# A recurrence's chunk products cut into bank halves, and its neighbour stages taken into the programs beside it

## The chip, the cores and the metric

The kernel runs on the eight NeuronCores of one Trainium2 chip. Each core computes one of eight batch rows with the same program; nothing passes between them. The metric is the device time in microseconds of the slowest core. Each core has five engines that run their own instruction lists in order and meet through semaphores: PE (TensorE) multiplies matrices into the accumulators in PSUM (eight banks of 512 float32 columns), DVE (VectorE) and ACT (ScalarE) work elementwise on PSUM and SBUF, POOL (GpSimd) works on SBUF alone, and SP (SyncE) issues transfers. POOL also issues the transfers that convert float32 weights to bf16.

## The reference

Two decoder layers on x of 2048 tokens by 1024 channels per core. Each layer is x += norm(mixer(norm(x))), then x += norm(FFN(norm(x))), where norm is an RMS norm over channels with a gain. Layer 0's mixer is an RWKV-7 recurrence of 16 heads of 64, layer 1's is a sliding-window attention. The part that matters here, cut from the reference:

```
h = rms_norm(x, norm_g[0, 0])                    # first norm
xx = shift(h) - h
r, k, v = [(h + xx * mu[i]) @ w_rkv[.] ...]      # mixes, then projections
w, a, g  from low-rank products of h and shift(h)
S = S * d_t + (S a_t) b_t + v_t k_t ;  y_t = S r_t        # per head
y = group_norm(y) * gn_g + gn_b + bonus ; z = y * g
x = x + rms_norm(z @ w_o, norm_g[0, 1])          # output projection
x = x + rms_norm(conv_ffn(rms_norm(x, norm_g[0, 2])), norm_g[0, 3])
```

The kernel computes the recurrence in chunks of 64 tokens: in a chunk, the inverse of a triangular 64 by 64 matrix replaces the step-by-step update.

## The kernel before, in words

The program is a row of blocks. Within a block each engine has its own list; at its end all engines meet. The blocks are `setup` (constants), `prenorm` (first norm), `lora_weights` (low-rank weights), `rwkv` (the recurrence), an empty block that clears semaphores, `rwkv_out` (output projection and its norm) and `tail` (both feed-forwards and the attention). Tokens go in four groups (tg) of 512.

`prenorm` loads x, squares it on ACT, sums over channels with a matmul by ones, takes Sqrt on ACT and a reciprocal on DVE, and scales on DVE into `hT` (bf16). After that `lora_weights` loads the low-rank weights with POOL and multiplies them by the token-mix factors.

`rwkv` works in slots. A unit is two heads (128 channels) by 512 tokens; there are 32. Slot u does three things side by side, interleaved by a list written out by hand for each engine: it projects unit v = u+1 (`logits`, `key`, `receptance`, `value`, `gate` on PE, `rates`, `decays` on ACT, `scan`, `key_scale`, `receptance`, `bonus` on DVE, `products` on POOL), it builds the chunk matrices and the inverse of unit u, and it runs four steps of the chain over chunks for older units (`step_w`, `step_u`, `step_s`, `step_y`). For unit u, PE writes the products of eight chunks into the two banks `AB`: first the b matrices (`matrices_b`, which also writes a second product to bank `BC`), which DVE masks into `ab`; then the k matrices into the same two banks, masked into `ak`; then five powers of the triangular matrix (`power`, copied out by ACT in `powers`), each from the copy of the last. So `AB` passes seven times from PE to a reader and back in a slot. The inverse grows beside it in `BC` (`inverse` on PE, `factor` on DVE). At every eighth unit DVE forms the mixed inputs of the next 512 tokens (`mixed`).

POOL's list in a slot is: weights of unit u+2, `one`, `variance`, `output`, `step_s`, `products`, two `step_s`, `chunk_decay`, `step_s`. DVE's is: `matrices_b`, `variance`, `matrices_k`, `scan`, `key`, `normalise`, `step_s`, then `factor`, `key_norm` and the rest.

`rwkv_out` loads the 2 MB of `w_o_rwkv` and x again once the recurrence is over (x's place is used by the recurrence), and then for each group of 512 tokens projects (64 matmuls), copies on DVE, squares on ACT, takes root and reciprocal, multiplies on POOL and adds to x on DVE. `tail` begins with the norm ahead of the first feed-forward for the two first groups, then `up` projects 44 blocks of 128 channels in pairs of banks; ACT's `bias`, DVE's `conv` and POOL's `gated` follow each.

The lines of the profile: 160 x load, 189 squares of the first norm, 211 its scaling, 282 to 294 low-rank weights, 799 mixes, 406 projections, 511 and 865 b matrices on PE and mask of the k matrices on DVE, 539 powers on PE, 733 and 735 their copies on ACT, 739 `step_w` on ACT, 834 `key_scale`, 854 `bonus`, 883 and 887 `step_s` on DVE, 947 to 956 `products`, 983 and 988 `output` on POOL, 750 and 751 `output` on ACT, 1029 load of w_o_rwkv, 237 its projection, 255 and 273 update and norm, 1549 scaling ahead of the first feed-forward, 1174 `up`, 1406 `bias`, 1757 the attention's output norm on POOL.

## Time and profile before

| | |
|---|---|
| three runs | 2596.8, 2704.09 (median), 2824.95 us |
| the profiled execution | 2601.17 us |
| its span (first to last instruction, slowest core) | 2599.6 us |
| PE busy | 2029.0 us (78%) |
| DVE / ACT / POOL busy | 1643.2 / 1110.4 / 1044.2 us |
| stages of the span | first norm and low-rank weights to 87; recurrence 87 to 1079.5; output projection and first scaling to 1260; the rest to 2599.6 |

A row of the timeline gives start, duration, engine, line, operation, tiles and shapes; in brackets stands how long the engine had stood idle before it and what ended that. Busy PE time contains overlap: a matmul's record runs past the start of the next, so the rate is read from starts. The sum of the prediction is made within the profiled execution, not against the median.

### The profile page before, as it was taken

What the parts mean: (1) busy time and instruction counts of PE and PEld (TensorE: products, weight loads), DVE (VectorE), ACT (ScalarE), POOL (GpSimd) and SP (SyncE); (2) the same over time, 40 slices, a digit from 0 to 9 for tenths busy, and PEclk for the clock granted to TensorE, in tenths of its full rate; (3) what the DMA queues carried; (4) which work ended last, traced back from release to release, by engine and by line L of the source; (5) the groups of instructions that cost most, each with busy time, mean ns of one, the idle gap of its engine ahead of it and who ended that gap; (6) DMA issues with size and microseconds to landing.
All of it is one profiled execution on the core that took longest, in us unless ns stands there. A gap on an engine that the chain in (4) does not pass through costs nothing.

```text
span 2599.6 us, 61634 instructions; the slowest of 8 cores (2576.5 to 2599.6 us)
## 1 busy us (share of the span) xinstructions
PE 2029.0 (78%) x23556; PEld 1085.1 (42%) x23840; DVE 1643.2 (63%) x2279; ACT 1110.4 (43%) x1723; POOL 1044.2 (40%) x1052
## 2 busy tenths in 40 slices
PE   2477777777777776264899999996888799999994
PEld 0145445545554555121344444443444344444441
DVE  5466766676667665166677188348577677619824
ACT  3155455545554554011554155323446555324411
POOL 0334345434544453234444065253243264308514
PEclk8689888988988987587899999998999899999997
DMA  4312021202111210320444446511001043446542
GB/s 144 47 36 39 14 39 27 39 14 39 27 27 26 39 27 3 61 102 0 69 74 74 72 74 120 120 33 33 1 1 18 1 70 65 73 73 112 100 79 79
DMA packets 55279, 136.15 MB, mean 52 GB/s; under 512 B 8112, under 2 KB 8112, under 8 KB 54736
## 3 DMA queue, kind: packets, MB, share of 16 engines
q0 software_dynamic: 38320, 99.76, 23.3%
q1 hardware_dynamic: 16672, 32.43, 3.7%
q8 instruction: 196, 3.21, 0.5%
q14 instruction: 91, 0.75, 0.1%
HBM read 223.53 MB, written 8.39 MB: 89 GB/s over the span
## 4 chain that ended last, share of the span: by engine, by line
PE 40%; DVE 4%; issue 3%; ACT 3%; DMA 1%; POOL 1%; DVEq 0%; ACTq 0%; POOLq 0%
PE pp L1174 19%; PE pp L1188 12%; PE pp L1271 2%; PE pp L1251 2%; DMA arena<-w_down 1%; ACT arena L1461 1%; DVE arena L1582 1%; PE pp L1305 1%; DVE arena L1549 1%; PE pp L1291 1%; DVE arena L1588 1%; PE pp L1159 1%; PE pp L1222 1%; POOL arena L1724 1%; DVE arena L1604 1%
## 5 line engine op out<-in xcount | busy, mean ns | idle before, releaser
L1174 PE MATMUL pp<-arena 128*128 128x512 bf16 x2761 | 611.6, 381 | 14.4 <-DVE arena L1549 6.5
L1174 PEld LDWEIGHTS pp<-arena 128*128 128x128 bf16 x2816 | 275.4, 98 | 348.9 <-issue 22.7
L1724 POOL TENSOR_TENSOR arena<-arena 128x1024 bf16<-128x1024 f32 x88 | 220.3, 2503 | 245.8 <-DVE arena L1560 118.9
L1188 PE MATMUL pp<-arena 128*128 128x512 bf16 x1380 | 309.9, 382 | 7.6 <-DMA arena<-w_down 6.1
L1406 ACT ACTIVATE arena<-pp,par_sb 128x1024 f32<-128x1024 f32 x176 | 211.3, 1202 | 240.9 <-PE pp L1174 234.4
L1556 DVE SCALAR_TENSOR_TENSOR arena<-pp,par_sb,arena 128x1023 f32<-128x1023 f32 x176 | 225.2, 1280 | 110.5 <-ACT arena L1406 109.9
L406 PE MATMUL pp<-arena 128*128 128x512 bf16 x645 | 212.5, 436 | 65.9 <-DVE arena L799 32.9
L1558 DVE SCALAR_TENSOR_TENSOR arena<-pp,par_sb,arena 128x1022 f32<-128x1022 f32 x176 | 225.6, 1282 | 18.7 <-DVE arena L1556 0.5
L1188 PEld LDWEIGHTS pp<-arena 128*128 128x128 bf16 x1408 | 138.2, 98 | 175.4 <-issue 11.9
L1577 DVE COPY arena<-pp 128x512 f32<-128x512 f32 x64 | 41.2, 686 | 256.5 <-PE pp L1188 256.5
L973 POOL TENSOR_TENSOR arena<-arena 128x128 f32<-128x128 f32 x128 | 52.8, 413 | 352.1 <-DVE arena L883 352.1
L875 DVE TENSOR_TENSOR arena<-pp,arena 128x512 bf16<-128x512 f32 x160 | 110.4, 690 | 123.8 <-PE pp L550 123.5
L733 ACT ACTIVATE arena<-pp 128x1024 bf16<-128x1024 f32 x128 | 130.7, 1021 | 78.9 <-PE pp L539 76.0
L1417 ACT ACTIVATE arena<-arena 128x512 bf16<-128x512 f32 x64 | 39.3, 629 | 272.2 <-DVE arena L1577 272.2
L1461 ACT ACTIVATE arena<-pp,arena 128x256 bf16<-128x256 f32 x256 | 100.4, 476 | 116.7 <-DVE arena L1604 116.7
L1701 POOL DMA_DIRECT2D arena<-w_up x176 | 99.4, 567 | 104.0 <-PE pp L1174 47.2
L739 ACT ACTIVATE arena<-pp 128x128 bf16<-128x128 f32 x128 | 35.0, 274 | 199.6 <-PE pp L570 199.2
L887 DVE TENSOR_TENSOR arena<-arena 128x128 bf16<-128x128 f32 x128 | 104.5, 817 | 22.2 <-DVE arena L883 22.2
L237 PE MATMUL pp<-arena 128*128 128x512 bf16 x250 | 64.9, 421 | 67.6 <-DVE arena L249 37.7
L539 PE MATMUL pp<-arena 64*64 64x64 bf16 x2560 | 108.3, 202 | 7.6 <-issue 7.5
L1411 ACT ACTIVATE arena<-arena 128x1024 f32<-128x1024 f32 x88 | 92.5, 1051 | 47.1 <-DVE arena L1563 28.7
L1604 DVE TENSOR_REDUCE arena<-pp 128x4 f32<-128x1024 f32 x64 | 78.2, 1221 | 43.8 <-PE pp L1296 43.6
(230 smaller groups left out, 4292.2 us busy)
## 6 DMA issues: line engine op xcount, KB each, us to landing
arena<-w_up POOLq DMA_DIRECT2D x176, 256.0 KB, 4.7
arena<-w_rkv POOLq DMA_DIRECT2D x32, 768.0 KB, 6.7
arena<-w_down POOLq DMA_DIRECT2D x32, 704.0 KB, 7.2
arena<-x SPq DMA_DIRECT2D x8, 2048.0 KB, 23.5
y<-arena SPq DMA_DIRECT2D x32, 256.0 KB, 3.0
arena<-w_q SPq DMA_DIRECT2D x16, 256.0 KB, 3.7
arena<-w_o_rwkv POOLq DMA_DIRECT2D x1, 2048.0 KB, 21.3
arena<-w_kv SPq DMA_DIRECT2D x8, 256.0 KB, 5.9
```

The source lines that it names most:

```text
L406: ins = e.matmul(k.bank(bk), wr[v % 2][:, i, kk, :], mix[i][:, kk, :], start=kk == 0, stop=kk == 7)
L539: ins = e.matmul(AB[hs[h], 512 + n * 64:512 + (n + 1) * 64], X[hs[h], n, :], XT[hs[h], n, :], start=True, stop=True)
L733: e.activation(XX[s % 2].rearrange("p x n s -> p (x n s)"), AB[:, :], AF.Copy).then_inc(a_X, 1)
L875: e.tensor_tensor(out, eight(BC), Tp[s % 2], ALU.add).then_inc(v_T, 1)
L887: e.tensor_tensor(Sb[(n + 1) % 2][:, c:c + 2, :], St, pcs[:, q % 3, :, n:n + 1].to_broadcast([128, 2, 64]), ALU.mult).then_inc(v_Sb, 1)
L1174: ins = e.matmul(pair(hf, n)[:, g * 512:(g + 1) * 512], wup[slot(n)][:, kk, :], hF[hf][:, kk, g * 512:(g + 1) * 512], start=kk == 0, stop= ...
L1188: ins = e.matmul(down_bank(hf, oc, g), wdn[oc % 2][:, kk, :], G[:, kk, g * 512:(g + 1) * 512], start=kk == 0, stop=kk == 21)
L1406: e.activation(cv[n % 4], pair(hf, n), AF.Identity, bias=cb(l, ch), scale=cw(l, 2, ch)).then_inc(a_cv, 1)
L1461: ins = e.activation(Pb[i % 2][:, hh, :], S[i % 2][:, hh * 256:(hh + 1) * 256], AF.Exp, bias=nm[i % 4][:, hh:hh + 1])
L1556: e.scalar_tensor_tensor(C[:, 1:1024], ps[:, 0:1023], cw(l, 1, ch), C[:, 1:1024], ALU.mult, ALU.add).then_inc(v_c1, 1)
L1558: e.scalar_tensor_tensor(C[:, 2:1024], ps[:, 0:1022], cw(l, 0, ch), C[:, 2:1024], ALU.mult, ALU.add)
L1724: e.tensor_tensor(G[:, i, :], cv[b], cv[b + 1], ALU.mult).then_inc(g_G, 1)
```

## The change

Four things change.

1. **Halves.** `matrices_b`, `matrices_k` and `power` work on four chunks at a time (z = 0, 1), each half in a bank of its own, on PE and on the engine that reads it. The second product of the b matrices gets a function of its own (`matrices_n`).
2. **Order in a slot.** The lists of PE, ACT, DVE and POOL are written anew. On DVE `scan` goes ahead of the k masks, `step_s` ahead of `normalise`, `key_scale` ahead of `receptance`; on ACT the first half of the second power's copy goes ahead of `step_w`; on POOL `variance` and `one` lead, `step_s` and `products` go ahead of `output`.
3. **First norm in the recurrence's block.** `setup`, `prenorm` and `lora_weights` go; their work stands at the head of the lists of `rwkv`, with Ln and Exp on ACT for root and reciprocal, and the first group's differences on POOL. x lies in SBUF by token group.
4. **Output projection in the tail.** `rwkv_out` goes; `w_o_rwkv` is loaded in slot 31, where the mixes lay, and the projection with its norm heads the lists of `tail`, copies shared by DVE and ACT. The fourth group's norm and update run beside the first feed-forward. The scaling of groups 2 and 3 moves to blocks 28 to 43.

```diff
-        self.xT = self.f32(OFF_X, 8 * T).rearrange("p (c t) -> p c t", c=8)
+        self.xT = self.f32(OFF_X, 8 * T).rearrange("p (g c t) -> p g c t", g=4, c=8)
@@ rwkv, PE @@
-        def matrices_b(u):
+        def matrices_b(u, z):
...
-            w.wait_ge(a_X, 5 * u)
-            w.wait_ge(v_T, 5 * u)
-            for n in range(8):
+            w.wait_ge(a_X, 10 * u - 1 + z)
+            for n in range(4 * z, 4 * z + 4):
...
-        def power(u, s):
+        def power(u, s, z):
...
-                w.wait_ge(a_X, 5 * u + s - 1)
+                w.wait_ge(a_X, 10 * u + 2 * s - 3 + z)
...
+        for tg in range(4):
+            norm_stat(tg)
         hidden(0, 0)
         for u in SLOTS:
...
-            if b: matrices_b(u)
+            if b: matrices_b(u, 0)
+            if b: matrices_b(u, 1)
             if a: logits(v)
+            if b: matrices_n(u)
+            if u >= 3: variance(u - 3)
             if a: key(v, 0)
-            if u >= 3: variance(u - 3)
             if ch: step_w(s)
             if a: key(v, 1)
             if a: key(v, 2)
+            if b: matrices_k(u, 0)
+            if b: matrices_k(u, 1)
             if a: key(v, 3)
-            if b: matrices_k(u)
+            if a: receptance(v, 0)
             if ch: step_u(s)
-            if a: receptance(v, 0)
+            if a: key_norm(v)
             if a: receptance(v, 1)
             if ch: step_s(s)
-            if b: power(u, 1)
+            if b: power(u, 1, 0)
+            if b: power(u, 1, 1)
+            if a: receptance(v, 2)
             if u >= 3: output_scale(u - 3)
-            if a: key_norm(v)
-            if a: receptance(v, 2)
-            if b: power(u, 2)
+            if b: power(u, 2, 0)
...
@@ rwkv, ACT @@
+            if b: powers(u, 1, 0)
+            if b: powers(u, 1, 1)
             if a: decays(v)
+            if b: powers(u, 2, 0)
             if ch: step_w(s + 1)
-            if b: powers(u, 2)
+            if b: powers(u, 2, 1)
             if ch: step_u(s + 1)
...
@@ rwkv, DVE @@
-            if b: matrices_b(u)
+            if b: matrices_b(u, 0)
+            if b: matrices_b(u, 1)
+            if a: scan(v)
+            if b: matrices_n(u)
+            if b: matrices_k(u, 0)
             if u >= 3: variance(u - 3)
-            if b: matrices_k(u)
-            if a: scan(v)
+            if b: matrices_k(u, 1)
             if a: key(v)
+            if ch: step_s(s)
             if u >= 3: normalise(u - 3)
-            if ch: step_s(s)
+            if a: key_norm(v)
             if b: factor(u, 2)
-            if a: key_norm(v)
+            if ch: step_s(s + 1)
             if b: factor(u, 3)
+            if a: key_scale(v)
             if a: receptance(v)
...
@@ rwkv, POOL @@
+        low_rank_loads()
...
+        low_rank()
+        first_delta(0)
+        first_delta(1)
+        w.wait_ge(v_h, 32)
+        weights(0)
...
+        for kk in range(2, 8):
+            first_delta(kk)
         for u in SLOTS:
...
+            if u >= 3: variance(u - 3)
+            if b: one(u)
+            if ch: step_s(s)
             if u + 2 < NU: weights(u + 2)
-            if b: one(u)
-            if u >= 3: variance(u - 3)
+            if u == NU - 1: out_weights()
+            if a: products(v)
             if u >= 3: output(u - 3)
-            if ch: step_s(s)
-            if a: products(v)
...
@@ tail, PE @@
-        pre_stat(0, 0)
+        for q in range(32):
+            z_out(q)
+            if q >= 3: z_stat(q - 3)
+            if q == 23: pre_stat(0, 0)
+        z_stat(29)
+        z_stat(30)
         pre_stat(0, 1)
+        z_stat(31)
@@ tail, ACT @@
+        for q in range(32):
+            if q % 2 == 1: z_copy(q)
+            z_square(q)
+            if q in (10, 18, 26): z_rstd(q // 8 - 1)
+            if 13 <= q < 21: pre_square(0, 0, q - 13)
+            if q == 25: pre_rstd(0, 0)
+            if q >= 24: pre_square(0, 1, q - 24)
         pre_rstd(0, 1)
+        z_rstd(3)
@@ tail, DVE @@
+        for q in range(32):
+            if q % 2 == 0: z_copy(q)
+            if 12 <= q < 20: z_update(0, q - 12)
+            if 22 <= q < 30: z_update(1, q - 22)
+            if q >= 26: scaled(0, 0, q - 26)
...
+        for oc in range(3):
+            z_update(2, oc)
+        for c in range(8):
+            scaled(0, 1, c)
+        for oc in range(3, 8):
+            z_update(2, oc)
@@ tail, POOL @@
+        for tg in range(3):
+            for oc in range(8):
+                z_norm(tg, oc)
@@ tail, SP @@
+        load_x(k, e, w, d_x, lambda tg: None)
+        w.wait_ge(v_zx, 24)
```

In the tail, `z_out(q)` is eight matmuls of 512 columns for channel block q % 8 of group q // 8, `z_stat` one matmul by ones, `z_copy` the copy out of PSUM, `z_rstd` an Ln and an Exp, `z_norm` POOL's multiplication by the factor and `z_update` DVE's addition to x. In the recurrence, `normed` is DVE's scaling into `hT` and waits for the Exp of its group; `first_delta` is POOL's difference of neighbouring tokens for one of eight channel blocks, and waits for the mix two blocks earlier; `low_rank` waits until the first group is scaled, loads four weights over x's place and multiplies; `weights(0)` waits until all four groups are scaled; `out_weights` waits until all projections are done.

## Rows read from the trace of the kernel before

**Rows 1.** Busy time by stretch: PE, weight loads, DVE, ACT, POOL, clock, DMA, GB/s.
```profile
130.00:1030.00 900.00, 671.36 (x16083) 445.83 (x16233) 624.53 (x1019) 473.26 (x816) 400.86 (x480) 0.89 0.16 29
408.30:433.32 25.02, 19.73 (x504) 13.78 (x504) 17.37 (x29) 13.95 (x27) 12.71 (x16) 0.89 0.19 34
1105.00:1236.00 131.00, 71.94 (x282) 29.95 (x288) 84.11 (x68) 25.26 (x39) 50.97 (x34) 0.76 0.14 51
```

**Rows 2.** Timeline, the span's first 110 us: start, duration, engine, line.
```profile
20.56 1.28 ACT L189 ACT_TABLE_LOAD   x1 [20.56 <-DMA arena<-x]
33.38 4.27 ACT L189 ACTIVATE arena<-arena 128x512 bf16<-128x512 f32 x8 [0.24 <-DMA arena<-x]
58.53 5.39 DVE L211 SCALAR_TENSOR_TENSOR arena<-arena,par_sb 128x512 bf16<-128x512 f32 x8
77.46 1.04 POOL L293 TENSOR_TENSOR arena<-arena,par_sb 128x512 bf16<-128x512 bf16 x1 [7.66 <-DMA arena<-g]
83.75 2.32 POOL L294 TENSOR_TENSOR arena<-arena,par_sb 128x1280 bf16<-128x1280 bf16 x1
88.27 2.07 DVE L799 SCALAR_TENSOR_TENSOR arena<-arena,par_sb 128x512 bf16<-128x512 f32 x3
109.30 4.81 PE L406 MATMUL pp<-arena 128*128 128x512 bf16 x12 [7.45 <-DVE arena L799]
```

**Rows 3.** Timeline, from the recurrence's end to the first feed-forward.
```profile
1078.26 1.26 POOL L988 TENSOR_TENSOR arena<-arena 128x512 bf16<-128x512 f32 x1
1083.84 0.64 POOL L1029 DMA_DIRECT2D arena<-w_o_rwkv  x1 [4.31 <-POOLq L103]
1105.63 16.04 PE L237 MATMUL pp<-arena 128*128 128x512 bf16 x62 [29.68 <-DMA arena<-w_o_rwkv]
1129.54 12.36 DVE L255 SCALAR_TENSOR_TENSOR arena<-arena,par_sb 128x512 f32<-128x512 f32 x8 [1.58 <-POOL arena L273]
1241.59 0.63 ACT L1399 ACTIVATE arena<-arena 128x512 f32<-128x512 f32 x1
1242.32 13.94 DVE L1549 SCALAR_TENSOR_TENSOR arena<-arena,par_sb 128x512 bf16<-128x512 f32 x16 [8.04 <-ACT arena L1399]
1260.08 1.20 ACT L1406 ACTIVATE arena<-pp,par_sb 128x1024 f32<-128x1024 f32 x1 [12.29 <-PE pp L1174]
```

**Rows 4.** Chain of waits, one piece: matmuls at full rate.
```profile
1318.95 1.73 PE pp L1174 x8
```

**Rows 5.** Timeline, POOL beside the second feed-forward: the same multiplication by a factor.
```profile
2088.32 4.95 POOL L1757 TENSOR_TENSOR arena<-arena 128x512 f32<-128x512 f32 x4
```

**Rows 6.** Timeline, one slot of the recurrence, 408.3 to 433.3, and the next one's start.
```profile
412.96 1.22 DVE L865 TENSOR_TENSOR arena<-pp,cstb_sb 128x1024 bf16<-128x1024 f32 x1 [1.98 <-PE pp L523]
417.34 0.28 DVE L883 TENSOR_TENSOR arena<-pp,arena 128x128 f32<-128x128 f32 x1
419.60 1.02 ACT L733 ACTIVATE arena<-pp 128x1024 bf16<-128x1024 f32 x1
420.44 1.18 POOL L947 TENSOR_TENSOR arena<-arena 128x512 bf16<-128x512 f32 x1
425.68 0.69 DVE L834 TENSOR_TENSOR arena<-pp,arena 128x512 bf16<-128x512 f32 x1
426.39 1.02 ACT L733 ACTIVATE arena<-pp 128x1024 bf16<-128x1024 f32 x1
433.32 0.63 PE L511 MATMUL pp<-arena 64*64 64x128 bf16 x16
434.16 0.59 ACT L750 ACTIVATE arena<-pp 128x512 f32<-128x512 f32 x1
434.64 0.60 ACT L751 ACTIVATE arena<-pp 128x512 bf16<-128x512 f32 x1
435.86 1.14 POOL L934 TENSOR_TENSOR arena<-arena,cstb_sb 128x512 bf16<-128x512 bf16 x1 [0.77 <-DVE arena L859]
436.97 1.67 POOL L961 TENSOR_TENSOR arena<-arena,cst_sb 128x8 f32<-128x8 f32 x1
```

More of the change, by code:

```diff
@@ L22 @@
 ASZ = 201664
+OFF_WO = OFF_H + 61440
 class Waits:
@@ L516, in matrices_b, with matrices_k @@
             ins.then_inc(p_mn, 1)
-        def matrices_k(u):
+        def matrices_k(u, z):
             w.wait_ge(g_kt, u + 1)
-            w.wait_ge(v_ab, u + 1)
-            for n in range(8):
+            w.wait_ge(v_ab, 2 * u + z + 1)
+            for n in range(4 * z, 4 * z + 4):
                 for h in range(2):
@@ L751, in output, with norm_square, norm_rstd @@
             e.activation(ysq, BE, AF.Square).then_inc(a_y, 1)
+        def norm_square(tg, c):
+            w.wait_ge(d_x[tg], 16)
+            w.wait_ge(p_ns, tg - 1)
+            e.activation(nsq[tg % 2][:, c, :], X(tg, c), AF.Square).then_inc(a_nsq, 1)
+        def norm_rstd(tg):
+            w.wait_ge(d_cst, 32)
+            w.wait_ge(p_ns, tg + 1)
+            w.wait_ge(v_h, 8 * (tg - 1))
+            e.activation(nr[tg % 2], k.bank(tg % 2), AF.Ln, bias=k.eps_rms, scale=1.0 / D).then_inc(a_nl, 1)
+            w.wait_ge(a_nl, tg + 1)
+            e.activation(nr[tg % 2], nr[tg % 2], AF.Exp, scale=-0.5).then_inc(a_nr, 1)
+        for tg in range(4):
+            for c in range(8):
+                norm_square(tg, c)
+            norm_rstd(tg)
+        w.wait_ge(v_h, 32)
         hidden(0)
@@ L1080, in tail @@
     hx = k.f32(RF + 768, 44)
+    zT = k.zT
+    wz = k.bf(OFF_WO, 8 * 1024).rearrange("p (k f) -> p k f", k=8)
+    RZ = OFF_H + 32832
+    z2 = [RW + 10240] + [RZ + 2048 * i for i in range(5)] + [RS, RS + 2048]
+    yo = [[k.f32(a + 2048 * c, 512) for c in range(8)] for a in (RO, RC)] + [[k.f32(a, 512) for a in z2]]
+    yo.append(yo[0])
+    zsq = [k.bf(RR + 1024 * i, 512) for i in range(2)]
+    zr = k.f32(RR + 2048, 512)
     wq = k.bf(R[0], 8 * 1024).rearrange("p (k f) -> p k f", k=8)
@@ L1327, in turn_o, with z_out, z_stat @@
             ins.then_inc(p_oT, 1)
+        def z_out(q):
+            tg, oc = q // 8, q % 8
+            w.wait_ge(d_wo, 16)
+            if q >= 4:
+                w.wait_ge(v_zc if q % 2 == 0 else a_zc, q // 2 - 1)
+            for kk in range(8):
+                ins = e.matmul(k.bank(q % 4), wz[:, kk, oc * 128:(oc + 1) * 128], zT[:, kk, tg * 512:(tg + 1) * 512],
+                               start=kk == 0, stop=kk == 7)
+            ins.then_inc(p_zo, 1)
+        def z_stat(q):
+            tg, oc = q // 8, q % 8
+            w.wait_ge(a_zl, tg - 1)
+            w.wait_ge(a_zq, q + 1)
+            e.matmul(k.bank(4 + tg % 2), k.onesb, zsq[q % 2], start=oc == 0, stop=oc == 7).then_inc(p_zs, 1)
         def layer(l):
-            n0 = 10 * l
+            n0 = 10
             for hf in range(2):
@@ L1404, in bias @@
             w.wait_ge(g_G, 22 * H + n // 2 - 1)
+            if l == 0 and hf == 0:
+                w.wait_ge(v_zx, 16)
             w.wait_ge(p_up, N + 1)
@@ L1484, in stage, with z_copy, z_square, z_rstd @@
             e.activation(out, stg[i % 2], AF.Copy, scale=gain).then_inc(a_stg, 1)
+        def z_copy(q):
+            w.wait_ge(p_zo, q + 1)
+            if q >= 24:
+                w.wait_ge(v_zx, q - 23)
+            e.activation(yo[q // 8][q % 8], k.bank(q % 4), AF.Copy).then_inc(a_zc, 1)
+        def z_square(q):
+            if q % 2 == 0:
+                w.wait_ge(v_zc, q // 2 + 1)
+            else:
+                w.wait_ge(a_zc, q // 2 + 1)
+            w.wait_ge(p_zs, q - 1)
+            e.activation(zsq[q % 2], yo[q // 8][q % 8], AF.Square).then_inc(a_zq, 1)
+        def z_rstd(tg):
+            w.wait_ge(p_zs, 8 * tg + 8)
+            w.wait_ge(g_zn, 8 * tg)
+            e.activation(zr, k.bank(4 + tg % 2), AF.Ln, bias=k.eps_rms, scale=1.0 / D).then_inc(a_zl, 1)
+            w.wait_ge(a_zl, tg + 1)
+            e.activation(zr, zr, AF.Exp, scale=-0.5).then_inc(a_zr, 1)
         def layer(l):
-            n0 = 10 * l
+            n0 = 10
             for hf in range(2):
@@ L1717, in gated @@
             w.wait_ge(p_dn, 8 * H)
+            if l == 0 and hf == 0:
+                w.wait_ge(p_zo, 32)
+                w.wait_ge(v_zx, 24 if i >= 16 else 0)
             if l == 1 and hf == 0:
@@ L1850, in build @@
         k = KB(nc, es, dram)
-        setup(k)
-        prenorm(k, 0, OFF_W, 0, load=True)
+        for i in range(4):
+            k.sem("d_x%d" % i)
+        k.sem("d_wo")
         before = list(k.sems)
```

450 lines of the change are left out of this document (201 added, 249 removed).

## The prediction, made before the changed kernel was run

> **What bounds the kernel now.** I first cut the span into stretches by engine [rows 1]. In the recurrence no engine is full: in 900 us PE's records cover 671, DVE's 625, ACT's 473, POOL's 401. It is bound by waits between engines. Between recurrence and first feed-forward PE is busy for 72 of 131 us at a clock of 0.76: there one stage waits for the other. Then I read the timeline at both ends of the recurrence [rows 2, 3]. At the start, x's first group has landed at 20.56, the last scaling ends at 63.9, only then are the low-rank weights fetched and multiplied (until 86.1), and the first projection runs at 109.30. At the end, POOL's last product ends at 1079.5, w_o_rwkv is asked for at 1083.84, PE begins at 1105.63, and the first block of the feed-forward reaches ACT at 1260.08. So 109 us lie ahead of the first projection and 180.6 us between recurrence and feed-forward, where the engines mostly take turns. Last I read one slot from the middle [rows 6], 25.0 us long [rows 1].
>
> **Start.** SP now asks for x behind two small loads, with no meeting of the engines between, so the first group lands about 7 us earlier, near 13.5. The third landed at 33.1 [rows 2], 12.6 after the first, so 6.3 a group: the fourth lands near 32.5. ACT needs for a group 4.27 of squares [rows 2], an Ln and an Exp of about 0.65 each [rows 3] and some 0.7 for PE's last sum: 6.3, as long as a group's landing. With a table load of 1.3 ahead, the fourth factor is there at 13.5 + 1.3 + 4 x 6.3 = 40, and DVE's eight scalings (5.39 alone) end at 46. The reciprocals are gone. POOL's low-rank work, 8.6 us (77.46 to 86.07 [rows 2]), starts when the first group is scaled and its four loads have landed, near 30, and lies beside the other groups. Then comes the mix: 24 instructions of 0.69 [rows 2] are 16.6. POOL now makes the differences, 1.26 each, by the nearest row (1078.26 [rows 3]). Its third one stands behind the wait for all four groups, the w_rkv load and the memsets, near 51.5; that costs DVE about one. If POOL and DVE do not hinder each other the mix ends at 64. They do hinder each other: in the old norm an update and a multiplication took 1.55 as a pair (1129.54 [rows 3]), where POOL's multiplication alone takes 1.24 [rows 5]. For six differences that adds 2. The first projection then stands at 66 instead of 109: **43 us less**, bounds 35 (every difference in series with the mixes, 7.6 more) and 50 (no hindrance, x sooner).
>
> The Trainium skill, "SBUF — State Buffer", section "Terms", says that DVE and POOL share a pair of SBUF ports which one instruction holds to its end, so that the loser is fully blocked; by it the start would give 35, the low bound. The pair's row is between: 1.55 is less than 1.24 and 0.67 in series.
>
> **Between recurrence and feed-forward.** w_o_rwkv is asked for in slot 31, ahead of two slots with no new unit; it took 21.3 from asking to landing (1083.84 to 1105.2 [rows 3]), less than slot 31 alone, so that wait is gone. What covers it is the end of the chain; without that cover it costs those 21. Behind the meeting of the engines (4.1, from 1079.5 to 1083.6) PE starts at once. A channel block is eight matmuls, 1.73 [rows 4], and one sum of 0.22; 32 of them are 62.3. The first matmuls run at half clock: 62 took 16.04 instead of 13.4 [rows 3], 2.6 more. Two sums ahead of the feed-forward are 3.5. The last copy, square, Ln and Exp take 2.4. Then DVE's eight scalings for group 1: 16 took 13.94 [rows 3], so 7.0, minus what overlaps; and one half product, 1.7, with 0.8 of hand-overs. From the meeting's end to the first feed-forward block at ACT: 62.3 + 2.6 + 3.5 + 2.4 + 7.0 + 2.5 = 80.3, less about 2 that PE does beside the last square: 78.3. Is anything slower than PE there? POOL's norm of a group is 8 x 1.24 to 8 x 1.55 [rows 5, 3], 10 to 12.4, against PE's 15.6 a group; DVE and ACT have under 1.3 a block against 1.95. x's reload (four groups, the earliest update some 28 us in) is covered by the first group's products. SP's later loads now wait for 24 updates, with nothing urgent behind them. So 4.1 + 78.3 = 82.4 replace 180.6: **98 us less**, bounds 80 and 105. The fourth group's norm and eight updates move beside the first blocks, where DVE has about as much to do as PE; I put that at nothing, up to 3. The rest of the tail is the same work.
>
> **Slots.** Per slot the halves add instructions: five copies become ten and two masks four. Two 512 copies on ACT start 0.48 apart and the second takes 0.60 (434.16 and 434.64 [rows 6]), 1.08 against 1.02 for one of 1024: four pairs cost 0.2, on an engine with 11 of 25 idle. In exchange each hand-over starts half a product and half a copy earlier, some 0.7, seven times a slot.
>
> The Trainium skill, "ScalarE: Activation LUTs", section "What ACT_TABLE_LOAD costs", gives a plain activation a fixed 186 ns, of which 93 overlap back to back; by that rule the four pairs cost 0.4 a slot and an estimated 12 us over 31 slots, against the change. The rows give half of it.
>
> The order matters more. Before, the second power's copy starts at +11.3 from the slot's start (419.60 - 408.3) and the fourth's at +18.1 [rows 6], both behind `step_w` on ACT, which waits for DVE's `step_s`, 417.34, itself behind scan, key and normalise. These waits the new lists take away: I place the copies of the second power at +11.2 and +12.3, those of the fourth at +16 to +17. But the slot also runs through the key: scan, decays, POOL's products from +12.1, `key_scale` at +17.4 [rows 6], value, bonus, key tokens. Now scan starts when ACT's rates are done instead of behind the k mask (414.2, +5.9): `output`'s copies end at 435.24, +1.9, and three activations follow, the longest of 1024 columns (1.20 by the nearest row, 1260.08 [rows 3]), so near +4.4. But `variance` on DVE stands behind scan and the first k mask, at +7.3, and POOL's list starts with it: 1.67 and two small ones, which I put at 2.6 with their waits, `one` 1.14 [rows 6], and a `step_s` and a load, 1.0 (the load as 1083.84 [rows 3]); products start at +12.2, no earlier, though `output` (2.4) no longer stands ahead of them. `key_scale` comes at +17.1, and the 7.6 from it to the slot's end stay but for 0.4 of hand-overs. So what is late next is POOL, and I take 0.7 a slot: 31 x 0.7 = **22 us less**. Bounds per slot: 2.5 less (PE's 19.7 busy plus 2.8 of waits that no list takes away) and 1.5 more (all of DVE's 2.2 us wait for scan, now ahead of the k masks, less 0.7).
>
> **Sum.** 2601.2 - 43 - 98 - 22 = **2438 us**. This is within the profiled execution, 2601.17, which is close to the lowest of the three runs and 4% under their median.
>
> **Rivals.**
> - *Halves pay in full*, slots of 22.5 to 23.5: for it, PE's 19.7 and DVE's 17.4 of 25 [rows 1]; against it, POOL's products, which nothing advances. 2601 - 141 - 31 x 2 = 2398; 0.20.
> - *Slots 0.5 to 2.5 longer*: PE waits at `output_scale` for POOL's variance, which comes 4 us later than before, with the second power behind it. In my walk it is ready at +10.1 where PE stands at +8.8. 2460 + 31 x 1.5 = 2506; 0.18.
> - *Slower than before*: the same place, but closed into a loop: late variance, late `output_scale`, late `normalise`, `key_norm` behind it on DVE, late `key_scale`, and thus the next slot's scan. It must cost more than (141 + 52) / 31 = 6.2 a slot to end over 2%; the four pieces in series (2.6 of POOL, and by estimate 1.1 for the scale's matmuls, 0.7 for normalise, as 425.68 [rows 6], 1.3 for key norm's four small instructions) are 5.7. At 6.5 a slot: 2662. 0.03.
> - *POOL and DVE take turns in the stages that now lie side by side*: the start gains 8 less, and the joined norms cost 1.24 + 0.67 = 1.91 a pair instead of 1.55, 32 x 0.36 = 11, with as much again where DVE's copies stand behind them: 2438 + 30 = 2468; 0.09. The port rule cited above would do this.
> - *PE stays at half clock in the joined projection*: 256 x 0.2 = 51 more, 2489. Against: with no idle stretch of 12 us between groups, PE works there as it does in the feed-forward. 0.04.
> - *The halves do nothing because PE's list is in order and the key path ends last anyway*: 2460; 0.08, inside the range of the forecast.
>
> **How the numbers follow.** The forecast (slots 0 to 1.5 less) gets 0.38, its own range 2410 to 2465. With the rivals the range of 8 in 10 is 2370 to 2505: below it lie slots shorter by over 2.9, above it the longer half of the second rival and the slower one. A measurement of this kernel can tell about 2% from no change. Faster by over 2% means under 2549: every case but the slower one and the far end of the longer slots, 0.93; within 2% 0.04; slower 0.03.
>
> **What would show it.** Start: first projection near 66, POOL's differences between DVE's mixes. Between: PE without a gap over 2 us from the projection's first matmul to its last, about 65 us, first `bias` some 82 after the recurrence's last POOL row. Slots: `key_scale` still some 17 after the slot's start, POOL's pow waiting for DVE. It would be wrong if `products` started well before +12, or if PE stood at `output_scale` for over 3 us in each slot.

## The result and the profile after

The changed kernel took **0.9703 of the time before** (95% interval 0.9679 to 0.9726), 2521 us where the kernel before takes 2597: faster by 3.0%. The direction was right, but 2521 lies above the range of 2370 to 2505, and 83 us above the forecast of 2438. Both kernels have executions in which some cores are granted a lower clock; the ratio leaves them out.

The stretches show where it went wrong. Windows of the two kernels from the first projection to the end of POOL's last product (from, to, length, busy PE, weight loads, DVE, ACT, POOL, clock, DMA share, GB/s), the changed kernel first:

```profile
77.92:1083.30 1005.38, 719.79 (x16529) 471.01 (x16686) 608.50 (x1120) 501.82 (x1008) 410.08 (x511) 0.86 0.16 29
```

```profile
109.30:1079.50 970.20, 701.43 (x16529) 464.79 (x16686) 642.29 (x1056) 487.11 (x848) 423.34 (x510) 0.87 0.15 27
```

The recurrence is 35.2 us **longer**, where 22 less were predicted. The start gave 109.30 - 77.92 = 31.4 (predicted 43). From POOL's last product to the first block of the feed-forward it now takes 93.1 instead of 180.6, 87.5 less (predicted 98); the rest is 4 longer. The sum, -31.4 + 35.2 - 87.5 + 4, is the 79.5 by which the two profiled spans differ (2599.6 and 2520.1).

**Start**, timeline of the changed kernel (start, duration, engine, line, operation, count, idle before it and its releaser); the rows answer to [rows 2]:

```profile
15.46 1.28 ACT L642 ACT_TABLE_LOAD   x1 [15.46 <-DMA arena<-x]
...
36.59 5.39 DVE L827 SCALAR_TENSOR_TENSOR arena<-arena,par_sb 128x512 bf16<-128x512 f32 x8 [1.45 <-ACT arena L650]
43.33 13.72 DVE L827 SCALAR_TENSOR_TENSOR arena<-arena,par_sb 128x512 bf16<-128x512 f32 x8 [1.35 <-ACT arena L650]
56.98 20.68 DVE L713 SCALAR_TENSOR_TENSOR arena<-arena,par_sb 128x512 bf16<-128x512 f32 x24
...
42.78 1.04 POOL L953 TENSOR_TENSOR arena<-arena,par_sb 128x512 bf16<-128x512 bf16 x1 [11.31 <-DMA arena<-g]
43.78 1.48 POOL L954 TENSOR_TENSOR arena<-arena,par_sb 128x512 bf16<-128x512 bf16 x1
...
53.58 2.93 POOL L960 TENSOR_TENSOR arena<-arena 128x512 f32<-128x512 bf16 x2
...
77.92 2.29 PE L265 MATMUL pp<-arena 128*128 128x512 bf16 x5 [10.88 <-DVE arena L713]
```

POOL waits 11.31 us for the low-rank loads and starts its multiplications at 42.78, just as DVE starts the fourth group's scalings. From there both are slow: POOL's same 512 columns take 1.48 instead of 1.04, DVE's eight scalings 13.72 instead of 5.39.

**Join**, timeline of the changed kernel, the answer to [rows 3]:

```profile
1082.05 1.26 POOL L933 TENSOR_TENSOR arena<-arena 128x512 bf16<-128x512 f32 x1
1088.48 8.01 PE L1302 MATMUL pp<-arena 128*128 128x512 bf16 x31 [9.09 <-PEq L104]
1114.45 12.56 POOL L1811 TENSOR_TENSOR arena<-arena 128x512 f32<-128x512 f32 x8 [23.35 <-ACT arena L1497]
1115.82 3.35 DVE L1657 SCALAR_TENSOR_TENSOR arena<-arena,par_sb 128x512 f32<-128x512 f32 x2 [1.02 <-POOL arena L1811]
...
1160.50 0.63 ACT L1389 ACTIVATE arena<-arena 128x512 f32<-128x512 f32 x1
1161.14 2.07 DVE L1657 SCALAR_TENSOR_TENSOR arena<-arena,par_sb 128x512 f32<-128x512 f32 x3
1163.05 6.30 POOL L1811 TENSOR_TENSOR arena<-arena 128x512 f32<-128x512 f32 x4
1163.13 9.41 DVE L1569 SCALAR_TENSOR_TENSOR arena<-arena,par_sb 128x512 bf16<-128x512 f32 x8
...
1176.36 1.20 ACT L1398 ACTIVATE arena<-pp,par_sb 128x1024 f32<-128x1024 f32 x1 [13.92 <-PE pp L1140]
```

The projection starts at once, without a wait for its weights. The last eight scalings start 2 us after their factor (three updates stand ahead) and take 9.41 beside POOL's norm of the fourth group.

**Slots.** Taken over the 24 slots behind the fourth that hold no mix, a slot (scan to scan on DVE) takes 28.47 us instead of 26.67. The 25.0 of the slot I read [rows 6] was one of the shortest. Its list of waits (engine, line, releaser, us in total, times, longest), from 177 to 1030 us, and PE's own from 177 to 1083:

```profile
POOL arena L906 <- DVE arena L808: 169.2, 29, 7.0
...
PE pp L320 <- POOL arena L911: 25.4, 26, 1.5
```

```profile
PE pp L265 <- issue: 18.7, 102, 0.3
PE pp L407 <- issue: 14.0, 11, 5.1
PE pp L320 <- issue: 9.4, 4, 4.0
PE pp L408 <- issue: 5.5, 3, 3.6
...
PE pp L439 <- issue: 4.1, 1, 4.1
PE pp L466 <- issue: 3.2, 1, 3.2
```

By the first fence POOL's pow waits 6 us a slot for DVE's small addition, and PE 1 us for the scale that follows. That is the place of my second rival, and my first theories came from this fence alone. The second fence became the main thing: `issue` is time in which PE waited for nothing the profile shows, single stands of 3 to 5 us. I read it late.

### The profile page after: what moved, and what is told of

Read it like the earlier page. It is cut to its first block, busy times and chain, and to the rows that moved or that the text cites. A ratio compares the mean times of both kernels' runs of the same rounds, so it can differ in the third digit from the quotient of the medians.

```text
span 2520.1 us, 62285 instructions; the slowest of 8 cores (2491.4 to 2520.1 us)
## 1 busy us (share of the span) xinstructions
PE 2038.1 (81%) x23556; PEld 1090.7 (43%) x23840; DVE 1568.5 (62%) x2311; ACT 1140.0 (45%) x1914; POOL 1034.2 (41%) x1052
## 3 DMA queue, kind: packets, MB, share of 16 engines
q8 instruction: 197, 3.23, 0.5%
## 4 chain that ended last, share of the span: by engine, by line
PE 44%; DVE 5%; issue 3%; ACT 3%; DMA 1%; POOL 0%; DVEq 0%; ACTq 0%; POOLq 0%
PE pp L1140 19%; PE pp L1154 12%; PE pp L1237 2%; PE pp L1302 2%; PE pp L1217 2%; ACT arena L1453 1%; DVE arena L1569 1%; DVE arena L1602 1%; PE pp L1271 1%; DVE arena L1576 1%; PE pp L1257 1%; DVE arena L1608 1%; PE pp L1188 1%; DVE arena L1624 1%; DMA arena<-w_down 1%
## 5 line engine op out<-in xcount | busy, mean ns | idle before, releaser
L1140 PE MATMUL pp<-arena 128*128 128x512 bf16 x2761 | 609.7, 380 | 18.8 <-DVE arena L1569 11.0
L1154 PE MATMUL pp<-arena 128*128 128x512 bf16 x1380 | 310.3, 382 | 10.2 <-DMA arena<-w_down 4.8
L265 PE MATMUL pp<-arena 128*128 128x512 bf16 x617 | 203.4, 433 | 72.3 <-DVE arena L713 30.0
L620 ACT ACTIVATE arena<-pp 128x512 bf16<-128x512 f32 (+1 forms) x320 | 164.4, 553 | 156.9 <-PE pp L408 155.7
L407 PE MATMUL pp<-arena 64*64 64x64 bf16 x2048 | 106.8, 201 | 25.5 <-issue 14.0
L799 DVE TENSOR_TENSOR arena<-pp,arena 128x128 f32<-128x128 f32 x128 | 36.9, 289 | 144.1 <-PE pp L455 143.8
L408 PE MATMUL pp<-arena 64*64 64x64 bf16 x2560 | 121.6, 201 | 5.5 <-issue 5.5
L906 POOL TENSOR_TENSOR arena<-arena,cst_sb 128x8 f32<-128x8 f32 x32 | 53.3, 1667 | 172.1 <-DVE arena L808 172.1
L408 PEld LDWEIGHTS pp<-arena 64*64 64x64 bf16 x2560 | 98.1, 116 | 29.7 <-issue 29.6
## 6 DMA issues: line engine op xcount, KB each, us to landing
arena<-w_o_rwkv POOLq DMA_DIRECT2D x1, 2048.0 KB, 14.3
```

What stands on the lines that cost most here:

```text
L265: ins = e.matmul(k.bank(bk), wr[v % 2][:, i, kk, :], mix[i][:, kk, :], start=kk == 0, stop=kk == 7)
L407: e.matmul(AB[hs[h], z * 512 + m * 64:z * 512 + (m + 1) * 64], XT[hs[h], n, :], X[hs[h], n, :], start=True, stop=True)
L408: ins = e.matmul(AB[hs[h], z * 512 + 256 + m * 64:z * 512 + 256 + (m + 1) * 64], X[hs[h], n, :], XT[hs[h], n, :], start=True, stop=True)
L620: e.activation(XX[s % 2][:, x:, 4 * z:4 * z + 4, :], AB[:, z * 512 + lo:(z + 1) * 512].rearrange("p (x n s) -> p x n s", n=4, s=64), AF.Co ...
L1140: ins = e.matmul(pair(hf, n)[:, g * 512:(g + 1) * 512], wup[slot(n)][:, kk, :], hF[hf][:, kk, g * 512:(g + 1) * 512], start=kk == 0, stop= ...
L1154: ins = e.matmul(down_bank(hf, oc, g), wdn[oc % 2][:, kk, :], G[:, kk, g * 512:(g + 1) * 512], start=kk == 0, stop=kk == 21)
```

## The experiments

**Theories.** 1a: POOL's list, which now starts with pow and runs without a gap to the last product, is the path. 1b, the mechanism of my second rival: PE's stand at the output scale is the price. 1c: the halves are, as more bursts on PE. Theory 2, formed after ten runs: POOL's load of the next projection weights, moved from the head of its list to a place ahead of the products, costs by its transfer. Ratios are to the kernel before, with 95% intervals; 0.001 is 2.6 us.

**1. The old recurrence between the new start and join.** Code and lists of the recurrence as before; only start and join changed.

```
 PE:  -power(u, s, 0) ... power(u, s, 1), matrices_b(u, z), matrices_n(u), ...   # new order
      +power(u, s), matrices_b(u), ...                                           # order of before
```

> The changed kernel's start and joined projection, with the recurrence's code and the order of its four engines as before the change (full chunks, no halves). Theory 1 (the loss lies in the slots themselves: first projection to POOL's last product took 1005.4 us after the change against 970.2 before): this kernel gives back those 35 us, 2521 - 35 = 2486 us, 0.957 of before. Rival (the recurrence is longer because of something around it, addresses or weights that now come beside it): it stays at 2521, 0.970. My prediction's walk (halves worth 22 us): 2521 + 22 = 2543, 0.979.

Measured 0.9633 (0.9579 to 0.9687), about 2502. The slots do cost, 18 us of 2521, half of the 35 that theory 1 expected: its 0.957 lies just outside the interval, and so does the rival's 0.970. The interval is wide, from two times, 2494 and 2514, so no size should be built on this run.

**2. DVE's addition first.**

```
 DVE:  if b: matrices_b(u, 1)
+      if u >= 3: variance(u - 3)
       if a: scan(v)
...
-      if u >= 3: variance(u - 3)
```

> The changed kernel with one move on DVE: the small addition that POOL's pow waits for stands ahead of the scan instead of behind the scan and three masks. Theory 1a (POOL's list is on the path: pow, one, step, load and products follow each other without a gap, 11.3 us from pow to the last product, and the pow waits 6 us for that addition): pow starts up to 2.8 us earlier in a slot, products as soon as the decays are there, about 1.4 us earlier, 28 x 1.4 = 39 us less: 2482 us, 0.955. Rival 1b (only PE's stand at the output scale matters, 29.9 us in all on 28 slots): 2521 - 30 = 2491, 0.959; told from 1a by the next kernel. Rival 1c (the price lies in the halves' bursts on PE, busy 0.85 us more a slot): no change, 2521, 0.970.

Measured 0.9555 (0.9538 to 0.9572), 39 less, as 1a had it. (Its stands of PE without a releaser, counted later from 177 to 1030 us, are longer than the changed kernel's, 57 us against 44.5, so this gain isn't the load's.) But PE's wait for POOL at the scale fell as well, from 25.4 to 1.4 us, so this run alone doesn't part 1a from 1b. POOL's wait fell from 169.2 to:

```profile
POOL arena L906 <- DVE arena L808: 42.5, 30, 1.8
```

**3. The scale later.**

```
 PE:   if b: power(u, 2, 1)
+      if u >= 3: output_scale(u - 3)      # from ahead of power(u, 2, 0)
 DVE:  if b: factor(u, 2)
+      if u >= 3: normalise(u - 3)         # from ahead of key_norm(v)
```

> The changed kernel with PE's output scale moved behind the second half of the second power, and DVE's normalise behind its first factor; DVE's addition and POOL's list are as in the changed kernel. Rival 1b (PE's stand at the output scale is the price): 29.9 us less, 2491, 0.959. Theory 1a (POOL's list is the path): no gain, 2521 within 8 us, 0.967 to 0.973.

Measured 0.9734 (0.9717 to 0.9752). No row of PE waiting for POOL at the scale is left, POOL's wait stays (166.0), and nothing is gained. That is what 1a expected, but it doesn't refute 1b, for PE's wait only moved on. It now stands at the inverse (L419) for POOL's `one`, which follows POOL's variance:

```profile
PE pp L419 <- POOL arena L879: 33.6, 22, 1.8
```

In the changed kernel this row had 0.3 us. Experiment 11, where the wait at the scale is still there, says more of 1b.

**4. The load behind the products.**

```
 POOL: if ch: step_s(s)
-      if u + 2 < NU: weights(u + 2)
       if a: products(v)
+      if u + 2 < NU: weights(u + 2)
```

> The changed kernel with POOL's request for the next weights (0.65 us of POOL, then 0.02 to the first product) moved from ahead of the products to behind them; the weights land 7.7 us after it and are needed over 15 us later. Theory 1a (POOL's list from pow to last product is on the path): 0.65 us a slot, 30 x 0.65 = 19 less, 2502, 0.963. Rivals 1b and 1c (PE's stand, PE's bursts): no change, 2521, 0.970.

Measured 0.9503 (0.9473 to 0.9534), 52 less: far more than the 19 of any theory that I had.

**5. Both.**

```
 DVE:  variance(u - 3) ahead of scan(v)           # experiment 2
 POOL: weights(u + 2) behind products(v)          # experiment 4
```

> The changed kernel with both moves at once: DVE's small addition ahead of the scan, POOL's load request behind the products. Alone they gave 0.9555 and 0.9503 of before. If both gained because POOL's list from pow to products was on the path, they overlap: with the addition first, POOL already waits 0.8 us a slot for the decays, so the load's 0.65 is hidden and the time stays at that of the better one, 2465 to 2480, 0.948 to 0.955. If they are two separate prices, they add: 2521 - 39 - 52 = 2430, 0.935.

Measured 0.9431 (0.9408 to 0.9453): between the two expectations. The two prices overlap in part only.

**6. The halves alone, in the old order.** The kernel of experiment 1 with each group as two, in place:

```
-      if b: power(u, 1)
+      if b: power(u, 1, 0)
+      if b: power(u, 1, 1)
```

> The kernel of the first experiment (start and join changed, recurrence in the old order, 0.9633 of before) with the halves alone: each matrix and power instruction group split in two at its old place in the old lists. My prediction's term (each hand-over starts earlier, 0.7 us a slot in all): 0.9633 x 2597 - 22 = 2480, 0.955. Rival (each half is a burst of PE of its own and each copy an instruction of its own, PE busy 0.85 us more a slot in the changed kernel): 2502 + 26 = 2528, 0.973. If halves weigh nothing and only the order counts: 0.963.

Measured 0.9568 (0.9547 to 0.9590): the halves cost nothing, and 1c falls. How much they gain is open. Against experiment 1 it is 17 us, with intervals that overlap. By the trace the recurrence takes 967.4 us beside the 970.2 of the kernel before, about the same:

```profile
77.54:1044.89 967.35, 734.91 (x16686) 463.27 (x16686) 642.88 (x1120) 497.42 (x1008) 424.48 (x511) 0.86 0.17 30
```

What costs is the new order: 0.9703 - 0.9568, 35 us.

**7. PE kept busy.**

```
+def keep(bk, n):                          # shortened
+    for _ in range(n):
+        e.matmul(k.bank(bk)[0:64, :], zeros, constants, start=False, stop=False)
 ...
+      if u >= 3 and a: keep(6, 3)
       if u >= 3: output_scale(u - 3)
 ...
+      if u >= 3 and a: keep(5, 2)
       if a: bonus(v)
```

> The changed kernel with five matmuls a slot added on PE that add zeros to an accumulation in progress (three ahead of the output scale, two ahead of the bonus, places where PE waits), 0.22 us each at full clock; nothing else is touched. In the changed kernel's trace, undisturbed slots with a granted clock of at least 0.925 take 26.84 us (9 of 24), those under 0.90 take 29.61 (14 of 24). Theory (a wait lowers the clock, and the lower clock makes the slot longer still): with PE busy in its waits more slots keep the clock, and the kernel gets faster in spite of the added work: 2521 - 24 x 1.2 = 2492, 0.960. Rival (the clock only mirrors the slot's length): the additions hide in the waits, 2521, 0.970, or cost their time, 28 x 1.1 = 31 more, 2552, 0.982.

Measured 0.9809 (0.973 to 0.9889), 28 more with a wide interval: the additions cost about their time. They stood at places where PE waits shortly, not where it stands long, so the run says little of the clock itself.

**8. Start and join without POOL beside DVE.**

```
 ACT:  +for lo, hi, i in ranges:  # low-rank: 48 Identity with scale=om or mu
 POOL: -e.tensor_tensor(la..., om), e.tensor_tensor(lb..., mu)
 POOL: z_norm(3, ...) at n = 2, 3 instead of 0, 1;  DVE: z_update(3, ...) at n = 4 to 7
```

> The changed kernel with two moves outside the recurrence. Start: the low-rank multiplications go from POOL to ACT (48 scaled copies, about 0.2 us each), so that the fourth group's scalings on DVE stand beside no POOL work. Join: POOL's norm of the fourth group comes two blocks later, so that it doesn't stand beside DVE's scalings of the second group. Theory (DVE and POOL hinder each other): the fourth scalings take 5.4 instead of 13.72, first projection at 71 instead of 77.9; the scalings of the second group 5.4 to 7 instead of 9.41, first block of the feed-forward 89 to 91 after the recurrence's last product instead of 93.1: 2521 - 7 - 3 = 2511, 0.966. Rival (the scalings took longer for another reason, x's or the low-rank loads): both stay, 2521, 0.970.

Measured 0.9678 (0.9663 to 0.9693), about 7 less; this interval and the changed kernel's overlap, so the reading rests on the timeline. There the fourth scalings (the last of 24) end at 48.9 and the first projection is at 71.12:

```profile
30.33 18.59 DVE L834 SCALAR_TENSOR_TENSOR arena<-arena,par_sb 128x512 bf16<-128x512 f32 x24 [0.80 <-ACT arena L650]
...
71.12 2.33 PE L265 MATMUL pp<-arena 128*128 128x512 bf16 x10
...
1073.38 1.26 POOL L940 TENSOR_TENSOR arena<-arena 128x512 bf16<-128x512 f32 x1
...
1154.83 5.38 DVE L1568 SCALAR_TENSOR_TENSOR arena<-arena,par_sb 128x512 bf16<-128x512 f32 x8
...
1164.02 1.21 ACT L1397 ACTIVATE arena<-pp,par_sb 128x1024 f32<-128x1024 f32 x1 [9.71 <-PE pp L1139]
```

The scalings take 5.38 instead of 9.41, and the first block comes 1164.02 - 1074.64 = 89.4 after the last product instead of 93.1. Both places came out as expected: it was POOL beside DVE.

**9. The load behind the products, POOL's time put back.** Experiment 4 with two small fills of a spare tile in the request's old place.

```
+if u + 2 < NU:
+    for i in range(2):
+        w.wait_ge(g_pad, 2 * (u + 1) + i)
+        e.memset(pad, 0.0).then_inc(g_pad, 1)
 if a: products(v)
```

> The kernel with POOL's load request behind the products (0.9503 of before, 52 us faster than the changed kernel, where the request's own 0.65 us a slot explains 19), and in the request's old place two small fills of a spare tile on POOL, about 0.25 us each and 0.2 of hand-over between them, 0.6 to 0.7 in all. Theory (it is POOL's time ahead of the products that costs, and the slots multiply it): the fills bring the 52 us back, 2521, 0.970. Rival (the transfer's own place in the slot costs, POOL's 0.65 only its 19): 2465 + 19 = 2484, 0.957.

Measured 0.9593 (0.9475 to 0.9712): the interval holds both expectations, so the ratio decides nothing. But its trace decided what to ask next. Up to 9 us into a slot the two kernels run alike, within 0.13 us, POOL's products included; then the changed kernel falls behind by 2 us in the next 10. That is while the load lands. So I went through PE's rows there. Timeline of the changed kernel, POOL's request and PE inside one group of 32 equal matmuls:

```profile
239.67 0.65 POOL L867 DMA_DIRECT2D arena<-w_rkv  x1
...
244.07 0.22 PE L407 MATMUL pp<-arena 64*64 64x64 bf16 x2
244.13 0.19 PE L408 MATMUL pp<-arena 64*64 64x64 bf16 x1
247.97 0.26 PE L408 MATMUL pp<-arena 64*64 64x64 bf16 x1 [3.65 <-issue]
247.97 0.31 PE L407 MATMUL pp<-arena 64*64 64x64 bf16 x2
```

In the middle of the group, between two matmuls that wait for nothing, PE stands 3.65 us, until 8.3 after the request. Windows around it (columns as above; the clock is the third number from the end, 1.00 being 2.4 GHz and 0.50 being 1.2):

```profile
240.00:244.30 4.30, 3.82 (x126) 2.71 (x125) 2.80 (x7) 2.22 (x6) 4.13 (x5) 1.00 0.81 129
244.33:247.97 3.64, 0.00 (x1) 0.01 (x2) 2.57 (x5) 0.00 (x0) 3.44 (x3) 0.96 0.34 69
247.97:251.00 3.03, 2.50 (x55) 2.07 (x57) 0.69 (x1) 2.00 (x5) 0.45 (x2) 0.50 0.03 5
251.00:254.00 3.00, 3.00 (x32) 1.16 (x31) 0.24 (x1) 0.66 (x2) 0.00 (x0) 0.50 0.00 0
254.00:257.00 3.00, 2.03 (x69) 1.64 (x71) 1.95 (x4) 0.96 (x3) 0.40 (x1) 0.91 0.00 0
```

PE works at full clock, stands while the DMA engines are busy, and then works 6 us at half clock: this stand is paid about twice. Over the recurrence PE stands so 20 times for more than 0.5 us, 44.5 us in all, 14 of them (37.4 us) 5 to 11 us after a load request; in the kernel before 11 times, 10.4 us.

**10. All that gained so far.** Experiments 5 and 8 together.

> All moves that gained, together: DVE's addition ahead of the scan, POOL's load request behind the products (0.9431 with both), the low-rank multiplications on ACT, the fourth group's norm two blocks later (7 us in the eighth experiment). The start and the join share nothing with the slots, so the gains add: 0.9431 x 2597 - 7 = 2442, 0.940. If the kept gain of the start is lost again in the first slots: 2449, 0.943.

Only one of its four times can be compared, 2448.15 us, and one time gives no ratio. By it the start's gain is not visible; experiment 12 takes its place.

**11. The load at the head of POOL's list.**

```
 POOL: +if u + 2 < NU: weights(u + 2)
        if u >= 3: variance(u - 3)
        ...
        if ch: step_s(s)
       -if u + 2 < NU: weights(u + 2)
```

> The changed kernel with POOL's load request at the head of POOL's list, where it stood before the change, ahead of pow, instead of between the state step and the products. In the changed kernel's recurrence PE stands 20 times over 0.5 us with no releaser in the profile, 44.5 us in all, 14 of them (37.4 us) 5 to 11 us after a load request, while the 768 KB land; in the kernel before 11 times, 10.4 us. Theory 2 (the transfer stops PE's instruction supply at this place of the slot): with the request about 14 us before the products the stands fall to 10 to 20 us, and with POOL's 0.65 a slot (19) the time falls by 45 to 53: 2470, 0.951. Theory 1a alone (only POOL's list counts): 19 less, 2502, 0.963. If neither: 0.970.

Measured 0.944 (0.942 to 0.9461), 2453: **68 us from one line moved**, more than expected. Of stands over 0.5 us, 8 are left from 177 to 1030 us, 10.6 us in all, as much as in the kernel before, and none 5 to 11 us after a request for these weights. The longest, 3.2 us, falls where the 2 MB of `w_o_rwkv` land. PE's first rows without a releaser, and the recurrence as a window:

```profile
PE pp L419 <- issue: 4.0, 4, 3.2
PE pp L407 <- issue: 3.0, 8, 1.0
PE pp L472 <- issue: 2.7, 1, 2.7
PE pp L320 <- issue: 1.7, 4, 0.5
```

```profile
78.44:1021.20 942.76, 718.40 (x16686) 451.43 (x16686) 607.25 (x1120) 501.34 (x1008) 409.65 (x511) 0.90 0.17 31
```

A slot takes 26.05. POOL still waits for DVE's addition (155.6) and PE for the scale (28.6), so neither, 1a nor 1b, is what made the slots longer than before.

**13. A small load at the changed kernel's place.**

```
+n = 3072 if v < 2 else 384
 e.dma_start(out=wr[v % 2]...[:, 0:n], in_=d["w_rkv"][v % 8, :, 0:n])
```

> The changed kernel with the request at the changed kernel's own place, but from the third unit on it moves only an eighth of the weights (96 KB instead of 768; the rest of the buffer keeps old weights, so the projections are computed from wrong weights; no instruction of PE, DVE or ACT changes). Theory 2 (the transfer stops PE): the stands without a releaser go, 68 less what POOL's request itself costs (0 to 19): 2453 to 2472, 0.944 to 0.951. Rival (POOL's time ahead of the products is the price): unchanged, 2521, 0.970.

Measured 0.9464 (0.9412 to 0.9517), 2458. POOL's request, its 0.65 us and every other instruction are where the change put them; only the bytes are fewer (from the third unit on the kernel leaves out seven eighths of the weights and projects with old ones), and 62 of the 68 us are back. PE's first rows without a releaser:

```profile
PE pp L419 <- issue: 4.0, 4, 2.1
PE pp L407 <- issue: 2.2, 5, 0.9
PE pp L464 <- issue: 1.6, 2, 1.2
PE pp L320 <- issue: 1.2, 3, 0.5
```

**14. The load first, POOL's time put back.** Experiment 11 with the fills of experiment 9 ahead of the products.

> The kernel with the load request at the head of POOL's list (0.944 of before), with two small fills on POOL, about 0.63 us in all, where the request stood in the changed kernel. Rival (POOL's time ahead of the products is the price): 30 x 0.63 = 19 us or, with what the slots multiply, up to the 68 come back: 2472 to 2521, 0.951 to 0.970. Theory 2 alone: no more than 0.4 us a slot (POOL's first product waits for the decays in part of the slots), 2453 to 2465, 0.944 to 0.949.

Measured 0.9476 (0.9436 to 0.9516): 0.0036 more than experiment 11, 9 us, and the intervals overlap. POOL's 0.65 is a small price at most; the transfer is the large one. Theory 2 holds from both sides.

**12. A version that beats both kernels.** The load first, DVE's addition ahead of the scan, and the start and join of experiment 8.

> The load request at the head of POOL's list, DVE's addition ahead of the scan, the low-rank multiplications on ACT and the fourth group's norm two blocks later. With the request behind the products the same set took 2448 us in its one profiled execution. If the stands of PE without a releaser are as short as in the kernel before (10 us instead of 33), 2448 - 20 = 2428, 0.935; if the request now delays pow, which comes early in this order, by its 0.65, 2448 + 0 to 10, 0.943 to 0.947.

Measured 0.9316 (0.9298 to 0.9335), 2423 us: 6.8% faster than before and 4.0% faster than the change. A slot takes 24.85 us, at a mean clock of 0.975 instead of 0.891 over these slots.

## Why the prediction was right or wrong

- **The slots, -22, was the step that failed.** It costed the moved load as part of "a `step_s` and a load, 1.0", POOL's time for asking, and gave the 768 KB themselves no place. In the old lists the request opens a slot, and the bytes land around the masks and the projections, which are 512 columns a matmul. Moved, they land beside the powers, the inverse and the steps, matmuls of 64 columns. With the load back at the head and all else as changed, the recurrence goes from the first projection at 78.44 to 1021.20, 942.8 us: 27 less than before, where 22 were predicted. The changed kernel's 1005.4 is 62.6 more. So the term for halves and lists was sized about right, in part by luck (its parts and its base follow), and a term of +62 was missing.
- **Its parts,** from first projection to POOL's last product. Halves in the old order: 3 less (970.2 to 967.4). The new lists with the load in its old place: 25 less (967.4 to 942.8). The load's new place: 63 more (942.8 to 1005.4). By the ratios, with experiment 1 as the base, the three are 17, 33 and 68; that base is the wide one.
- **The walk through a slot.** Products at +12.2 and `key_scale` at +17.1 were predicted. Over 22 slots of the changed kernel they come 12.1 and 18.3 after the slot's first chunk matmul, over 20 of the kernel before 12.5 and 17.7. So the walk held up to the products and broke behind them, where the weights land: `key_scale` came 1.2 late, and of "the 7.6 from it to the slot's end stay but for 0.4" 8.9 in the kernel before became 10.1. Both stretches hold the transfer or the half clock behind it. With the load first `key_scale` comes at 17.4, the rest takes 8.4, and the slot 25.8 instead of 26.6: about the 0.7 that I had taken.
- **One slot was read for all.** The slot of [rows 6] took 25.0, the mean was 26.67. What a slot costs is the mean. The list of PE's stands over the whole recurrence would have shown 10.4 us without a releaser in the kernel before, a first hint that something outside the lists holds PE.
- **The rivals.** "Slots 0.5 to 2.5 longer" at 2506 comes nearest to the time, with the wrong mechanism: PE did wait for POOL's variance, 1 us a slot, but with that wait still there (experiment 11) the slots were shorter than before; experiment 3 only moved it to the inverse. DVE's late addition is a price of its own all the same: ahead of the scan it gave 39 us in experiment 2. What it buys, the earlier products or the scale with the normalise behind it, wasn't separated. "The halves do nothing" is close to the trace of experiment 6 (2.8 us); the lists around them gained the 25 all the same. PE did not stay at half clock in the joined projection: from 1100 to 1150 us the clock is 1.00.
- **The start, -43, came out at -31.4.** x landed at 15.46 instead of 13.5, and the fourth factor at 43.2 instead of 40. The large miss is the low-rank work, placed "near 30, beside the other groups": its loads landed at 42.5, behind x, and it met the fourth scalings: 13.72 instead of 5.39. The mix then took 20.68, where 18 and 2 for the hindrance were allowed. Experiment 8 shows the cause. The hindrance that I had put at 2 us for six differences is a pair's price wherever DVE and POOL meet, and I had it meet in one place only.
- POOL's two differences and its multiplications took from 42.78 to 56.5 and DVE's scalings to 57.05, 14.3 us for both; alone they take 8.6 + 2.1 [rows 2, experiment 8] and 5.4, together 16.1. The Trainium skill, "SBUF — State Buffer", "Terms", has the loser of the shared ports fully blocked, which would be the 16.1. The trace lies between side by side and in turns, nearer to turns.
- **The join, -98, came out at -87.5**, inside its bounds. What was argued held: the weights' wait is gone and PE works at the feed-forward's pace. Three sizes were off: the last factor came 4.9 us later (PE stood 2.92 for a square behind a DVE copy that stood behind updates beside POOL), the scalings of the second group with the updates ahead of them took 11.4 instead of 7.0, the first block 3.8 instead of 2.5. The pair that I took at 1.55 measured 1.57 for POOL in the first group and 1.62 in the third; the error was to let only POOL's norm pay for it.

## What to carry to other kernels

A transfer has a place in the schedule even where nothing waits for it. When its request is moved, ask what runs while its bytes land, not what the request itself costs; the same 0.65 us instruction cost 68 us by its place, and the engine it hurt was not waiting for its bytes. Look for time without a releaser on the busiest engine, sorted by how long after a transfer's request it ends. And when two stages are put side by side, price every pair of DVE and POOL work that now meets, not the one pair that was planned.

## What the runs showed of the hardware

**PE can stand, with nothing in its list to wait for, while a large load lands.** Of the eleven stands of over 2 us in the changed kernel's recurrence, ten ended 7.4 to 9.4 us after a request of 768 KB. The stands over 0.5 us fell from 44.5 us to 10.6 when the request moved to the slot's head (experiment 11) and to 7.5 when it carried an eighth of the bytes (experiment 13); the kernel before has 10.4.

**What PE stands for is its own instructions.** The DMA table has a queue of kind "instruction", 197 transfers of 3.23 MB, so 16 KB each, on the same DMA engines. All 46 stands over 0.5 us in the traces of the two kernels and of experiments 11 and 13 (20, 11, 8 and 7) ended 2.2 to 3.0 us after such a transfer began. And a large load holds these transfers up: in the changed kernel, from 177 to 905 us, 3 of them began 1 to 5 us after a request for weights and 21 from 5 to 7 us; with the small load at the same place 19 and 7. How the DMA engines come to serve the load first is not shown. In the stand above the transfer falls into the two microseconds in which the load ends. DMA table of the changed kernel from 244 to 246 us (queue, packets, MB, share of 16 engines):

```profile
q0 software_dynamic: 61, 0.30, 73.7%
q8 instruction: 1, 0.02, 3.0%
```

That the projections suffer less fits this: a matmul of 512 columns keeps PE busy for 0.22 us and one of 64 columns for 0.015 to 0.03, so among small ones PE uses up instructions some ten times as fast. In the 8 us behind a request PE starts 21 matmuls a us in the changed kernel and 11 with the request at the slot's head.

The Trainium skill, "Runtime: NRT & Kernel Launch", "Instruction fetch mechanics", has each engine's sequencer refill its instructions by its own DMA queue in blocks of 16 KiB, at a cost that is mostly hidden. The 16 KB agree with the trace; by the rest the place of a load would have cost nothing, and here it cost 62 to 68 us.

**Most long stands are paid a second time by the clock.** In the windows of experiment 9 PE had 1.00 before the stand and 0.50 for 6 us after it. Of the eleven stands of over 2 us, ten were followed by 3 to 6.5 us at 0.50; after one, of 2.07 us, the clock stayed at 1.00. Over the changed kernel's 24 slots without a mix, nine at a mean clock of 0.925 or more took 26.84 us, fourteen under 0.90 took 29.61. In experiment 11 nineteen of them are at 0.925 or more.
